# Mixture-of-experts steps of four 32-row tiles instead of two 64-row tiles, with five weight slots

**Profile.** How to read it: one execution, slowest core, us unless ns; L and a number is a source line. 1 busy time by engine, 2 the same in 40 slices (tenths; PEclk the granted TensorE clock), 3 DMA queues, 4 the chain that set the end, 5 groups by cost and what they waited for, 6 DMA issues and landing times.

```text
span 1292.9 us, 16676 instructions
## 1 busy us (share of the span) xinstructions
PE 1066.4 (82%) x5599; PEld 676.9 (52%) x5600; DVE 460.6 (36%) x943; ACT 322.1 (25%) x612; POOL 187.6 (15%) x314
## 2 busy tenths in 40 slices
PE   3699999999987899778889998368999998999700
PEld 0365778899984565545447886323433333334200
DVE  1543353233337877434344453800000000000058
ACT  1422121101115565423331221001222221212133
POOL 0112000100001221003310111011111211112024
PEclk9699999999998999888958999568999999999965
DMA  8798101111102212099743103825669999984065
GB/s 284 281 335 317 54 1 49 37 33 50 49 6 66 66 47 58 8 314 326 253 126 132 49 33 124 339 90 217 252 251 393 350 374 399 414 347 147 36 214 189
DMA packets 70012, 229.86 MB, mean 178 GB/s; under 512 B 12716, under 2 KB 25388, under 8 KB 54578
## 3 DMA queue, kind: packets, MB, share of 16 engines
q1 hardware_dynamic: 53922, 185.84, 39.0%
q0 software_dynamic: 16016, 43.00, 9.5%
HBM read 212.50 MB, written 27.32 MB: 185 GB/s over the span
## 4 chain that ended last, share of the span: by engine, by line
PE 70%; DVE 9%; DMA 7%; issue 7%; ACT 4%; SPq 1%; POOL 1%; POOLq 0%; ACTq 0%; DVEq 0%
PE psum L925 15%; PE psum L563 7%; PE psum L909 7%; DMA wada<-in_w_ada_dram 4%; PE psum L685 4%; PE psum L686 4%; PE psum L687 4%; PE psum L621 4%; PE psum L623 3%; PE psum L622 3%; PE psum L706 2%; PE psum L893 2%; PE psum L760 2%; PE psum L715 2%; ACT pexp L1068 2%
## 5 line engine op out<-in xcount | busy, mean ns | idle before, releaser
L925 PE MATMUL psum<-wgu,xT 128*64 128x512 f32 x864 | 200.7, 618 | 26.1 <-issue 22.9
L925 PEld LDWEIGHTS psum<-wgu,xT 128*64 128x64 f32 x864 | 67.9, 142 | 140.4 <-issue 137.0
L1666 DVE SCALAR_TENSOR_TENSOR gated<-th,psum 128x256 f32<-128x256 f32 x27 | 11.4, 421 | 354.8 <-ACT th L1204 354.8
L909 PE MATMUL psum<-wdn,hidT 128*64 128x512 f32 x216 | 98.3, 598 | 15.1 <-issue 15.0
L910 PE MATMUL psum<-wdn,hidT 128*64 128x512 f32 x216 | 98.4, 598 | 0.0
L685 PE MATMUL psum<-hTH,wcvH 128*128 128x352 f32 x288 | 93.9, 326 | 2.1 <-DVE wcvL L1307 2.1
L686 PE MATMUL psum<-hTH,wcvL 128*128 128x352 f32 x288 | 93.0, 323 | 0.0
L687 PE MATMUL psum<-hTL,wcvH 128*128 128x352 f32 x288 | 92.9, 323 | 0.0
L621 PE MATMUL psum<-wH,hTH 128*128 128x512 f32 (+1 forms) x216 | 88.2, 408 | 2.4 <-DVE hTL L1296 2.4
L706 PE MATMUL psum<-kT,qz 128*128 128x512 f32 (+3 forms) x192 | 77.6, 519 | 14.9 <-ACT pexp L1068 13.3
L623 PE MATMUL psum<-wH,hTL 128*128 128x512 f32 (+1 forms) x216 | 85.9, 398 | 0.0
(11 more groups left out here) (279 smaller groups left out, 1757.6 us busy)
## 6 DMA issues: line engine op xcount, KB each, us to landing
wgu<-in_w_gate_dram SPq DMA_DIRECT2D x32, 1024.0 KB, 10.0
wgu<-in_w_up_dram SPq DMA_DIRECT2D x32, 1024.0 KB, 12.2
wdn<-in_w_down_dram SPq DMA_DIRECT2D x32, 1024.0 KB, 11.3
wada<-in_w_ada_dram SPq DMA_DIRECT2D x24, 1024.0 KB, 7.5
kseq<-in_cache_k_dram SPq DMA_DIRECT2D x64, 256.0 KB, 3.5
vseq<-in_cache_v_dram POOLq DMA_DIRECT2D x64, 256.0 KB, 3.5
yg<-y_scratch SPq DMA_DIRECT2D x16, 512.0 KB, 5.0
wcv<-in_w_in_dram SPq DMA_DIRECT2D x12, 512.0 KB, 3.8
```

The costliest lines, as they stand in the source:

```text
L909: mm(psum[0:HT, 5 + n, :], hidT[:, c, 0:HT], wdn[sa][:, c, a], start=(c == 0), stop=(c == FC - 1))
L925: last = mm(psum[lo:lo + HT, 2, :].rearrange("p (g n) -> p g n", g=2), xT[:, c, lo:lo + HT], wgu[s][:, :, c, :], start=(c == 0), stop=(c = ...
```

**Timings so far.**

| what | value |
|---|---|
| device time, median of three | 1300.9 us |
| profiled execution | 1294.72 us, span 1292.9 us, mean granted clock 0.912 |
| PE, DVE, ACT, POOL busy | 82%, 36%, 25%, 15% |
| instructions | 16,676 |
| instruction queues q8 and q14, whole span | 0.82 MB in 50 packets, 0.20 MB in 24 |
| expert steps | 27, first gate/up products at 853.33 us |
| last gap before down products ends | about 1227 us |
| DMA share and rate, 970 to 1060 us | 0.94, 368 GB/s |
| DMA share and rate, 1060 to 1170 us | 0.96, 385 GB/s |
| one VectorE pass over a row tile at the end | 1.20 to 1.28 us, four per tile |

**Task.**

```python
mod = silu(c) @ w_ada + b_ada                    # shifts, scales and gates, per sequence
...
x = x + g_a * mix                                # attention and convolution
h2 = rmsnorm(x, ln_ffn) * (1 + sc_f) + sh_f
# top-1 group of 8 experts, then top-2 experts inside it; combine = their weights
for e in range(32):
    hid = silu(h2 @ w_gate[e]) * (h2 @ w_up[e])              # 1024 -> 256
    out = out + combine[:, e:e+1] * (hid @ w_down[e])        # 256 -> 1024
x = x + g_f * out
y = rmsnorm(x, ln_final)
```

**Change tried.** Tiles have 32 rows, and a step takes four of them, each on a column tile of 32. The table that the branches read holds, per tile, a code of slot, turn and expert parity. There are five slots, so the tree has 5 x 2 x 2 x 2 = 40 copies of the products, and each copy has twice the matmuls, half as wide in weights. One step stands before the loop and none behind it. VectorE multiplies the products by the routing weight and the gate as they leave PSUM (ScalarE copied them before), so the end only adds. The first eight chunks of w_ada have a slot each, and small loads go to GpSimd's queue.

```diff
-HT = P // 2
-MAXS = (2 * TOK // HT + NE + 1) // 2
+LANES = 4
+LW = P // LANES
+MAXS = (2 * TOK // LW + NE + LANES - 1) // LANES
...
-SLOTS = 4
+SLOTS = 5
...
         def expert_steps(eng, step, mid):
 
-            step(0, 0, 2)
-            step(1, 1, 2)
+            step(0, False)
             with eng.Fori(0, mid) as m:
-                step(m + 2, 2, 2)
-            step(mid + 2, 2, 1)
-            step(mid + 3, 2, 0)
...
-        def in_slots(eng, ea, eb, body):
-
-            for hi in range(2):
-                with eng.If((((ea >> 1) + (1 - hi)) & 1) > 0):
-                    for lo in range(2):
-                        with eng.If(((ea + (1 - lo)) & 1) > 0):
-                            for far in range(2):
-                                with eng.If(((eb - ea + (1 - far)) & 1) > 0):
-                                    sa = 2 * hi + lo
-                                    body(sa, (sa + far) % SLOTS)
+                step(m + 1, True)
+
+        def code_of(eng, lane):
+
+            return eng.value_load(plan[0:1, bass.ds(lane, 1)], min_val=0, max_val=CODE_MAX)
+
+        def in_slots(eng, codes, body):
+
+            def lanes(k, slots, turns):
+                if k == LANES:
+                    body(slots, turns)
+                    return
+                for far in range(2):
+                    with eng.If((((codes[k] >> 6) - (codes[k - 1] >> 6) + (1 - far)) & 1) > 0):
+                        at_ = slots[-1] + far
+                        lanes(k + 1, slots + (at_ % SLOTS,), turns + (turns[-1] + at_ // SLOTS,))
+
+            first = codes[0]
+            with eng.If(((first >> 2) & 1) > 0):
+                lanes(1, (4,), (0,))
+            with eng.If((((first >> 2) + 1) & 1) > 0):
+                for hi in range(2):
+                    with eng.If((((first >> 1) + (1 - hi)) & 1) > 0):
+                        for lo in range(2):
+                            with eng.If(((first + (1 - lo)) & 1) > 0):
+                                lanes(1, (2 * hi + lo,), (0,))
...
-            load_ada(0)
-            load_ada(1)
-            sp.wait_ge(W["bias_clear"], 2)
...
-            for m in range(2, 6):
+            for m in range(DC):
                 load_ada(m)
...
+                codes = [code_of(pe, LANES * j + k) for k in range(LANES)]
+                turn = (codes[0] >> 3) & 7
                 pe.wait_ge(W["xT_sb"], j + 1)
 
-                def products(sa, sb):
-                    pe.wait_ge(W[f"wgu_in{sa}"], 32 * (ea >> 2) + 32)
-                    if sb != sa:
-                        pe.wait_ge(W[f"wgu_in{sb}"], 32 * (eb >> 2) + 32)
+                def products(slots, turns):
+                    for s, r in dict(zip(slots, turns)).items():
+                        pe.wait_ge(W[f"wgu_in{s}"], 32 * (turn + r) + 32)
                     for c in range(DC):
-                        for lo, s in ((0, sa), (HT, sb)):
-                            last = mm(psum[lo:lo + HT, 2, :].rearrange("p (g n) -> p g n", g=2), xT[:, c, lo:lo + HT],
+                        for k, s in enumerate(slots):
+                            r = slice(LW * k, LW * k + LW)
+                            last = mm(psum[r, 2, :].rearrange("p (g n) -> p g n", g=2), xT[:, c, r],
                                       wgu[s][:, :, c, :], start=(c == 0), stop=(c == DC - 1))
                     last.then_inc(S["gu_ps"], 1)
...
+            def weighted_rows(j, stored):
+                nc.vector.tensor_copy(wab[:, :], wmap[:, :, bass.ds(j, 1)].rearrange("p k n -> p (k n)")).then_inc(S["gmul_done"], 1)
+                dve.wait_ge(W["gmul_done"], 2 * j + 1)
+                TS(gmul[:, :], gate_fp[:, :], wab[:, 0:1], wab[:, 1:2], ALU.mult, ALU.add).then_inc(S["gmul_done"], 1)
+                dve.wait_ge(W["gmul_done"], 2 * j + 2)
+                dve.wait_ge(W["y_ps"], j + 1)
+                if stored:
+                    dve.wait_ge(W["y_out"], 16 * j)
+                TT(yrow[:, :], psum[:, 5:7, :].rearrange("p b n -> p (b n)"), gmul[:, :], ALU.mult).then_inc(S["y_done"], 1)
...
-                dve.wait_ge(W["scaled_done"], t + 1)
-                y0, y1 = yg[t % 3][0][0:n, :], yg[t % 3][1][0:n, :]
-                link(STT(y0, y1, cw[0:n, 1, t:t + 1], y0, ALU.mult, ALU.add))
-                link(TT(y0, y0, mod_row(t, (gate_fp, gate_fs)), ALU.mult))
+                dve.wait_ge(W[f"yg_in{t % 3}"], 32 * (t // 3 + 1))
+                y0, y1 = yg[t % NYG][0][0:n, :], yg[t % NYG][1][0:n, :]
+                TT(y0, y0, y1, ALU.add).then_inc(S["comb_done"], 1)
+                dve.wait_ge(W["comb_done"], 2 * t + 1)
+                if t == NT - 1:
+                    link(TT(y0, y0, gate_fs[0:n, :], ALU.mult))
                 TT(x1[0:n, t, :], x1[0:n, t, :], y0, ALU.add).then_inc(S["comb_done"], 1)
```

More of the change, by code:

```diff
@@ L34 @@
 FC = FE // P
-HT = P // 2
-MAXS = (2 * TOK // HT + NE + 1) // 2
+LANES = 4
+LW = P // LANES
+MAXS = (2 * TOK // LW + NE + LANES - 1) // LANES
 TCOLS = MAXS + 2
-HCOLS = 2 * MAXS + 2
-SLOTS = 4
+HCOLS = LANES * MAXS + LANES
+SLOTS = 5
+CODE_MAX = 65 * (NE - 1) + 3 * ((NE - 1) // SLOTS)
 def expert_at(k):
@@ L165, in build @@
         shift_s = at("shift_s", O_AB + 8 * K, [P, D]); scale_s = at("scale_s", O_AB + 12 * K, [P, D])
-        wada = [at(f"wada{i}", O_VKQ + 8 * K * i, [P, 4, 512]) for i in range(6)]
+        wada = [at(f"wada{i}", o, [P, 4, 512]) for i, o in enumerate([O_VKQ + 8 * K * k for k in range(6)] + [O_H, O_H + 8 * K])]
         cond = at("cond", O_MA, [NSEQ + 1, D]); cth = at("cth", O_MA + 4 * K, [NSEQ + 1, D])
-        lamv = at("lamv", O_MA + 8 * K, [P, 4, HD]); gsub = small[:, 96:224]
+        lamv = at("lamv", O_X + 29 * K, [P, 4, HD]); gsub = small[:, 96:224]
         mod = at("mod", O_X + 20 * K, [P, 3, 512]); lng = at("lng", O_X + 26 * K, [P, 512])
@@ L239, in build @@
         O_R = O_VKQ + 15 * K
-        rt = at("rt", O_R, [P, 3300])
+        rt = at("rt", O_R, [P, 3400])
         lsel = [at(f"lsel{i}", O_MA + 4 * K + 512 * i, [P, P]) for i in range(4)]
-        hsel = [at(f"hsel{i}", O_MA + 6 * K + 256 * i, [P, TCOLS]) for i in range(4)]
+        hsel = [at(f"hsel{i}", O_MA + 6 * K + 512 * i, [P, 2, TCOLS]) for i in range(4)]
         xrow = at("xrow", O_MA, [P, TCOLS], I32)
@@ L247, in build @@
         vmap = at("vmap", O_MA + 8 * K, [P, 3, TCOLS])
-        WSLOT = (O_W, O_W + 24 * K, O_W + 72 * K, O_W + 48 * K)
+        wmap = at("wmap", O_MA + 11 * K, [P, 2, TCOLS])
+        wab = at("wab", O_MA + 1152, [P, 2])
+        gmul = at("gmul", O_MA + 4 * K, [P, D])
+        WSLOT = (O_W, O_W + 24 * K, O_W + 72 * K, O_W + 48 * K, O_W + 96 * K)
         wgu = [at(f"wgu{i}", o, [P, 2, DC, FE]) for i, o in enumerate(WSLOT)]
@@ L254, in build @@
         sidx = at("sidx", O_MA + 1088, [P, 1], I32)
[L255 to L260, removed]
+        xg = at("xg", O_R + 24 * K, [P, D])
+        xT = at("xT", O_R + 28 * K, [P, DC, P])
+        th = at("th", O_R + 32 * K, [P, FE])
+        gated = at("gated", O_MA + 2 * K, [P, FE])
+        hid = at("hid", O_MA + 3 * K, [P, FE])
+        hidT = at("hidT", O_MA + 9 * K, [P, FC, P])
         yrow = at("yrow", O_MA + 12 * K, [P, D])
@@ L264, in build @@
         lnfin = at("lnfin", O_AB + 8 * K, [P, D])
-        yg = [[at(f"yg{i}_{k}", O_W + 8 * K * i + 4 * K * k, [P, D]) for k in range(2)] for i in range(3)]
-        fin = [at(f"fin{i}", O_W + 24 * K + 4 * K * i, [P, D]) for i in range(2)]
-        fjunk = at("fjunk", O_W + 32 * K, [P, D])
+        NYG = 6
+        yg = [[at(f"yg{i}_{k}", O_W + 8 * K * i + 4 * K * k, [P, D]) for k in range(2)] for i in range(NYG)]
+        fin = [at(f"fin{i}", O_W + 48 * K + 4 * K * i, [P, D]) for i in range(2)]
+        fjunk = at("fjunk", O_W + 56 * K, [P, D])
         ssq, rstd = small[:, 0:9], small[:, 9:18]
@@ L387, in load_x @@
                 sp.dma_start(xin[t % 3][0:rows(t), :], src).then_inc(S[f"x_in{t % 3}"], 16)
-            load_ada(0)
-            load_ada(1)
-            sp.wait_ge(W["bias_clear"], 2)
[L392 to L397, removed]
-            for m in range(2, 6):
-                load_ada(m)
[L400 to L406, removed]
+            for m in range(DC):
+                load_ada(m)
+                if m == 1:
+                    sp.dma_start(cst[:, P:], consts[:, P:NKEPT]).then_inc(S["const_in"], 16)
+                    sp.dma_start(sel[:, :], consts[:, NPICKED:]).then_inc(S["const_in"], 16)
+                if m == 5:
+                    load_x(0)
             for u in range(2):
@@ L496, in _ @@
             sp.wait_ge(W["x1_done"], 2 * NT)
-            for e in range(SLOTS - 1):
+            for e in range(3):
                 load_gate_up(e)
@@ L506, in _ @@
             sp.wait_ge(W["ssq2_done"], NT)
[L507 to L511, removed]
+            load_gate_up(3)
+            load_down(3)
+            sp.wait_ge(W["plan_done"], 2)
+            load_gate_up(4)
+            load_down(4)
+            mid = sp.value_load(plan[0:1, MID:MID + 1], min_val=NE // LANES - 1, max_val=MAXS - 1)
```

(161 more changed lines are left out.)

60 lines of the change are left out of this document (22 added, 38 removed).

**After the run.** Change in run time: +70.5%.

The changed kernel takes 2210.18 us (2209.54 to 2214.28, four runs) against 1298.33 us before: a ratio of 1.705 with a 95% interval of 1.701 to 1.710. The range ended at 1550 us.

What follows compares the result with a forecast made beforehand. The prediction took TensorE to bound the expert loop, DMA close behind. Steps of about 25 us, 21.5 of them, add 166 us, less 15 us at both ends: about 1440 us, 8 times in 10 between 1220 and 1550 us.

Steps and rivals of the forecast that it cites:

- the tiles and the products: Expert loop: 85 tiles of 32 rows, 21 or 22 steps; 64 records again about 7.1 us; 80 us less.
- DMA as the next limit: Expert loop, faster case: code arrives while TensorE works, steps stay at 13.5 us, kernel ends near 1215 us; faster 0.36.
- that the loop's code does not stay loaded: Expert loop: code grows from about 50 to about 470 KB, so every step pays for code not loaded, on several jumps.
- the price of one fetch: Branches of the expert loop: each jump into code not loaded costs about 2.2 us.
- the number of fetches: Each loop step: two to four jumps before gate/up, as many again around down, 11 us together.
- slower products: Gate/up products in newly fetched code: 8.78 us instead of 7.09, adding 1.7 us a step.
- the sum: Whole kernel: a step about 25 us, 21.5 steps 538 us instead of 372, less 15 us at both ends: about 1440 us.
- the ends: Kernel start loses some of its 31.74 us wait, the end one VectorE pass per row tile; together about 15 us.

**Why the prediction was right in direction and far too low.**

**Main cause.** The changed kernel took 2210 us instead of 1298 because TensorE waits for its own instructions: 929 us of gaps against 38 us before. Its 40 long leaves (the copies of the products at the ends of the branch tree) lie so far apart that the branches of a step land in code that is not loaded, again and again: about 18 blocks of 16 KB are fetched per step, at about 2.0 us of added time each. Three measurements show it. With the same trees and small leaves, the products behind the tree, the kernel took 1469 us and packets of code fell from 409 to 40. With these leaves filled up again with product code that never runs, it took 2320 us with 437 packets. And in all three kernels with such leaves, one with a quarter of the filling included (1955 us, 290 packets), the added time is 1.9 to 2.1 us per added packet.

**Right: the tiles and the products.** I had estimated 21 or 22 steps instead of 27, and the same 7.1 us for 64 half-width records. It was 21 steps, and without the trees 7.00 us of gate/up, 12.1 us a step and 1177 us in all: 114 us below the 1291.5 us of the kernel before on the same chip. That kernel did not wait for weights ahead of its products, so this is the most that the change could gain; against it the trees, with their code loads and weight waits, cost 1033 us. DMA as the next limit was right as well (415 GB/s, a share of 1.01).

**Right: that the loop's code does not stay loaded. Near, partly by luck: the price of one fetch.** The prediction took 2.2 us for a jump into code not loaded, as if the 4.39 us gap of the last unrolled step before held two jumps. The trace has one packet of code in that gap. Measured were 2.0 us for each packet added, counted over all packets, and 2.6 us for each that falls into a gap (3.0 and 3.4 us in the kernels with filled leaves and a quarter of the filling).

**Wrong: the number of fetches, the term that failed.** The prediction allowed two to four jumps before gate/up and as many around down, 11 us a step. Measured were 929 us of gaps in 21 steps, 44 us a step. The 369 packets that come on top of the tree with small leaves are 17.6 a step; at 2.0 us that is 35 us. The ways in alone were far above the allowance: the gaps before gate/up and before down add up to 640 us, 30 us a step, with about 9 packets in them. The ways out, the gaps behind the two trees, took another 290 us, 14 us a step, with about 4 packets; the prediction had hardly a term for them. The way to a leaf is not one jump: a condition that is not met jumps over a whole subtree to the next one, and behind the leaf all remaining conditions are passed in the same way. The step with all tiles in slot 4, first in the tree, waited 9.51 us to get in and 11.22 us to get out; the one in slot 3, last in the tree, 23.31 and 6.50 us.

**Wrong: the work of branching was left out.** I put all gaps down to code. With the code loaded (one packet in 450 us) the new trees still left 197 us of gaps, 9.4 us a step, against 38 us in 27 steps before; with the slower products and the weight waits they cost 292 us. 35 us of fetches and 9.4 us of branching make up the 44 us. The changed kernel's own gaps give nearly the same split without that run: 2.4 us for a gap without a packet, about 180 us in 74 gaps, and 2.6 us for each of 284 packets, about 750 us.

**Not exact: the sum.** A step of 13 to 14 us with 11 us of jumps and 1.7 us of slower products is 26 to 27 us, not 25, and the sum then ends near 1480 us, not 1440. The miss does not come from this.

**Partly wrong: slower products.** I had expected gate/up at 8.8 us after a gap; it was 9.4 us (197.7 us in 21 steps), against 7.00 us without gaps. Down products slowed as well, 119.1 / 21 = 5.7 us instead of 3.57 us without gaps, which I had not counted. The granted clock was 0.61 from 900 to 2100 us, and 0.99 from 900 to 1180 us before.

**Wrong in size, without weight: the ends.** I had 15 us for start and end together. The end gave 7.4 us; the start's 7 us were gone by the output projection.

**Left open.** How many blocks stay loaded was not measured. Nor was it separated what in loaded trees takes 9.4 us a step: the four loads of codes ahead of each tree, the conditions or the waits in the leaves. The kernels with small, filled and quarter-filled leaves and the one without trees ran once each; the differences read from them, 290 to 850 us, are far above the 16 us that seven runs of the kernel before spread over.

**What to carry to other kernels.**

Count the places that the branches land in, per pass of the loop, before adding ways to a tree: here each packet of code fetched cost about 2 us, on the way in and on the way out, and nothing in the row "issue" says why until the packets of the instruction queue are counted beside it. Small leaves that only choose, with one copy of the long work behind the tree, took the fetches away; the choice itself then still cost 9.4 us a step. Whether it can move to an engine that does not set the pace was not tried. When TensorE's busy time hardly changes and the span of a step grows fourfold (from 14.0 to 61.3 us here), divide the gaps by the packets first.

**What was not expected of the hardware.**

Code that a loop always jumps over cost almost nothing in the settled loop, at both lengths tried: with 8 and with 32 extra copies of the gate/up products, never run, the kernel before took 1331 and 1328 us, its settled steps took 13.2 to 13.3 us instead of 13.0 and had 3 and 4 packets in 300 us. The 30 us over the kernel before lie almost all in the first three and the last steps, which meet their code for the first time. The loop kept what it ran through, across a long jump forward and the jump back in every pass. The Trainium skill's "Runtime: NRT & Kernel Launch", section "Instruction fetch mechanics", describes a purely sequential fetch with no benefit of a cache; these two runs do not fit that, and the measurement decides. Where a step of the changed kernel passed many places far apart, what it had passed was gone by the next step: of two consecutive steps on the same way through the gate/up tree the first waited 9.51 us and the second 9.66 us, with 3 packets each.
